# A decoder step with block-sparse attention: weight pairs one ahead, w_out loads ahead of the last V, and head 7 moved into the tail

## The chip, the core and the metric

The kernel runs on one NeuronCore of one Trainium2 chip, as one program. The metric is the device time of that program in microseconds, the median of several runs. A profiled execution of the same program gives the trace; it has its own time.

## The reference, cut to what matters

One layer of a decoder is computed for 256 prompt tokens and 8 x 4 sample tokens (T = 288 columns together), all in float32, D = 2048.

```python
h = rmsnorm(x, norm1_g)
q, k, v, u = split(h @ w_in)            # 8 heads of 128; u: 1024 pooling channels
a_prompt = causal softmax attention with ALiBi over the 256 prompt tokens
a_sample = moba_sample(q, k, v, cache_k, cache_v, page_table)   # 16 pages of 128 old tokens a sequence,
                                        # top 3 of 8 blocks by q . mean(K), plus the sequence's own new tokens
p = pool_mixer(u, ...)                  # causal means over 2, 4, 8, 16 rows, then w_pool
x = x + concat(a, p) @ w_out
x = x + (silu(h2 @ w_gate) * (h2 @ w_up)) @ w_down              # h2 = rmsnorm(x, norm2_g)
y = rmsnorm(x, norm_f_g)
```

The new K and V rows, the pooling history and y are the outputs.

## The kernel before

All activations stand transposed: 128 channels on the partitions, 288 tokens in the columns. A weight tile of 128 x 1024 float32 is split into a high part (ScalarE, `hi`, L564, tile `w_hi`) and a low part (VectorE, `lo`, L818, tile `w_lo`, instruction at L821), and each product is three matmuls, high by high, high by low, low by high (L1378 to L1380 in `w_tile`). Raw tiles go through four slots `w_raw`; SP issues the load of tile n only when tile n - 4 has been used (`load`, L397, with `slot_free`). Every engine follows an order written out by hand, and SP is one queue, too: an issue that waits holds up all that is behind it.

The work stands in this order.
- Q: 16 tiles of w_in make the queries. `replicate_q` (L1431, matmuls at L1436) then spreads the sample queries, VectorE copies them into `qrep` and `qr`.
- Eight steps i = 0 to 7, one for each sample sequence, of four quads j = 0 to 3 of four pages; n = 4 i + j. A quad's K pages are transposed by VectorE (`turn_k`, L854), and TensorE makes the logits (`logits`, L1478, matmuls at L1491). At the step's end VectorE scales them (`scaled_logits`, L909); `block_sums` (L1442) adds over heads, `select_blocks` (L929) picks the blocks, `joint_max`, the exponent (`softmax_exp`, L609) and `p_turned` (L1454) follow in the next step's quad 0, and the values of step i - 1 are made in the quads of step i (`values`, L1464, matmuls at L1473, V pages in two buffers `vpage`). `combine` (L1502) adds a step's output over heads from `osb`, which ScalarE (`osb_low`) and VectorE (`osb_high`, L970) copy.
- In steps 0 to 5 each quad also computes two tiles of w_in for K, V and U, a pair (`kvu_tile`, L1495; 48 tiles, 24 pairs). Four tiles fill two banks, which `take_block` (L964) empties into `z`.
- In steps 6 and 7 each quad computes one prompt head h = 4 (i - 6) + j (`head_logits`, `head_turned`, `head_values` on TensorE at L1522, L1534, L1541; matmuls at L1530 and L1531, L1544 and L1545; `head_exp`, `head_hi` on ScalarE; `head_max`, `head_probs`, `head_lo` on VectorE), and pooling mixers r follow heads by `MIX_AT` (`mixer`, L1548, matmuls at L1557; `mixed`, L660). `own_logits` (L1561) makes the sample tokens' logits on their own new keys. All heads share the banks HB[0] and HB[1].
- The tail: 16 tiles of the pooling half of w_out (`w_out_pool`, L1636), and between them the last step's softmax, its values and the row blocks of K, V and U, which TensorE transposes (`rows_turned`, L1511, at L1384) and ScalarE and VectorE copy (`rows_out`, L626 and L976). Then the attention half of w_out and the SwiGLU stage with its three weights.

SP's queue (L386) issues, for each n: K quad n + 2, when logits(n) are done; a V quad, when the values two quads before are done; and the pair n + 2. V quads 30 and 31 come behind the last of these, and then w_out tiles 4 to 15:

```python
                if n == NQUADS * NB - 2:
                    load_out_pool(range(4))

            load_v(NQUADS * NB - 2)
            load_v(NQUADS * NB - 1)
            load_out_pool(range(4, 16))
```

Of the kernel before, what the change touches and what calls it, by code (L numbers as in the profile page):

```python
# [26 lines left out]
ACT = mybir.ActivationFunctionType  # L27
AX = mybir.AxisListType

P = 128  # L30
# [45 lines left out]
MIX_AT = {2: (0, 1), 3: (2,), 4: (3,), 5: (4,), 6: (5,), 7: (6, 7)}  # L76
# [91 lines left out]
def step_program(nc, A, O, at):  # L168
    ctx = ExitStack()
    with ctx:  # L170
# [216 lines left out]
        def _(sp):  # L387
# [167 lines left out]
        def _(act):  # L555
# [44 lines left out]
            def hi_kvu(i, j):  # L600
                if i < KVU_STEPS:
                    for k in (2 * j, 2 * j + 1):
                        hi(tile_at(T_KVU + 8 * i + k))
# [29 lines left out]
            def head_logits(h):  # L633
                act.wait_ge(a_in, h + 1)
                if h >= 2:
                    act.wait_ge(pt2_in, h - 1)
                elif h == 0:
                    act.wait_ge(w_used, T_KVU + KVU_TILES)
                nc.scalar.activation(px[:, h % 2, :], HB[0][:, 0:384], ACT.Copy, scale=SCALE).then_inc(a_out, 1)
# [8 lines left out]
            def head_turned(h):  # L648
                act.wait_ge(pt2_in, h + 1)
                if h >= 2:  # L650
                    act.wait_ge(po_in, h - 1)
                copy(ptp[:, h % 2, :], HB[1][:, 0:384] if h < H - 1 else bank[4][:, 0:384]).then_inc(pt2_ready, 1)

            def head_hi(h):
                act.wait_ge(po_in, h + 1)
                if h == 0:
                    act.wait_ge(vtok_stored, 32)
                copy(hh[:, h, 0:TP], (HB[0] if h < H - 1 else bank[5])[:, 0:TP]).then_inc(po_hi, 1)
# [23 lines left out]

            for i in range(KVU_STEPS, NB):
                for j in range(NQUADS):
                    h = NQUADS * (i - KVU_STEPS) + j
                    if j == 0:
                        save_comb(i - 2)
                        if h == 0:
                            softmax_exp(i - 1)
                            softmax_turned(i - 1)  # L690
                            rows_out(0)
                            rows_out(2)
                        head_logits(h)
                        if h:
                            head_turned(h - 1)
                            softmax_exp(i - 1)
                            softmax_turned(i - 1)
                            head_hi(h - 1)
                    else:
                        head_logits(h)  # L700
                        head_turned(h - 1)
                        head_hi(h - 1)
                    for r in MIX_AT.get(h, ()):
                        mixed(r)
                    if j == NQUADS - 1:
                        osb_low(i - 1)
                    if h < H - 1:
                        head_exp(h)
# [105 lines left out]
        def _(dve):  # L814
# [38 lines left out]

            def turn_k(i, j, pages_=range(4)):  # L854
# [104 lines left out]
            def lo_kvu(i, j):  # L959
                if i < KVU_STEPS:  # L960
                    for k in (2 * j, 2 * j + 1):
                        lo(tile_at(T_KVU + 8 * i + k))

# [37 lines left out]
            def head_lo(h):  # L1001
                dve.wait_ge(po_hi, h + 1)
                V.tensor_tensor(hl[:, h, 0:TP], (HB[0] if h < H - 1 else bank[5])[:, 0:TP],
# [48 lines left out]
            for i in range(KVU_STEPS):  # L1052
                lo_kvu(i, 0)
# [17 lines left out]
                take_block(2 * i + 1)  # L1071
# [4 lines left out]
            for i in range(KVU_STEPS, NB):  # L1076
                for j in range(NQUADS):
                    h = NQUADS * (i - KVU_STEPS) + j
                    if j == 0:
                        select_blocks(i - 1)  # L1080
                        if h:
                            head_max(h)
# [18 lines left out]
                    if h < H - 1:  # L1101
                        head_probs(h)
# [15 lines left out]

            select_blocks(NB - 1)
# [246 lines left out]
        def _(pe):  # L1366
# [155 lines left out]
            def head_logits(h):  # L1522
# [7 lines left out]
                PE.matmul(HB[0][:, 0:P], z[:, ZQ + h, 0:P], z[:, ZK + h, 0:P], start=True, stop=True)  # L1530
                PE.matmul(HB[0][:, P:384], z[:, ZQ + h, P:TP], z[:, ZK + h, 0:TP], start=True,  # L1531
# [37 lines left out]

            replicate_q()  # L1570
            for i in range(KVU_STEPS):
# [5 lines left out]
                kvu_tile(8 * i)  # L1577
                if i:
                    joint_max(i - 1)
                kvu_tile(8 * i + 1)  # L1580
                if i:
                    p_turned(i - 1)
                for j in range(1, NQUADS):
# [3 lines left out]
                    kvu_tile(8 * i + 2 * j)  # L1587
                    kvu_tile(8 * i + 2 * j + 1)
# [3 lines left out]
            for i in range(KVU_STEPS, NB):  # L1592
                for j in range(NQUADS):
                    h = NQUADS * (i - KVU_STEPS) + j
                    logits(i, j)
                    if j == 0:
                        block_sums(i - 1)
                        combine(i - 2)
                        if h == 0:
                            joint_max(i - 1)  # L1600
                            p_turned(i - 1)
                            pe.wait_ge(z_ready, 24)
                            for n in range(4):
                                rows_turned(n)
                            head_logits(h)
                        else:
                            head_logits(h)
                            pe.wait_ge(y_sc, 3)
                            head_turned(h - 1, HB[1])
                            joint_max(i - 1)  # L1610
                            p_turned(i - 1)
                            pe.wait_ge(a_out, h + 1)
                            head_values(h - 1, HB[0])
                    else:
                        head_logits(h)
                        if h == 1:
                            pe.wait_ge(tok_dve, 2)
                        elif h >= 3:
                            pe.wait_ge(y_sc, MIX_AT[h - 1][-1] + 1)
                        if h == 6:  # L1620
                            pe.wait_ge(so_taken, 1)
                        head_turned(h - 1, HB[1])
                        values(i - 1, j - 1)
                        pe.wait_ge(a_out, h + 1)
                        head_values(h - 1, HB[0])
                        if j == NQUADS - 1:
                            values(i - 1, j)
# [8 lines left out]
            def w_out_pool(k):  # L1636
# [4 lines left out]
                elif k == 1:  # L1641
                    pe.wait_ge(y_sc, 8)
# [23 lines left out]
            pe.wait_ge(own_ready, 1)  # L1666
            turn(bank[4][0:32, 0:32], so[:, :, :].rearrange("p b k -> p (b k)"), 32).then_inc(pTo_in, 1)
# [124 lines left out]
```

## Time and profile before

| what | us |
|---|---|
| median of 3 runs (lowest, highest) | 1513.01 (1512.33, 1513.9) |
| profiled execution, its own time | 1517.43 |
| its span in the trace | 1515.6 |
| TensorE busy in the span | 1413.9 (93%) |
| VectorE, ScalarE, GpSimd busy | 890.4, 503.2, 109.1 |
| mean granted TensorE clock | 0.974 |
| mean transfer rate of the span | 221 GB/s |

The span reaches from the first to the last instruction of the profiled execution. Its time is that of the program, with what lies around the span. The busy shares are means over stages of different kinds: TensorE is busy for 897.0 of the last 915 us, and for 471.7 of the 540 us between 60 and 600 us. The change is in those 540 us. A start in a row counts from the start of the span.

### The profile page before, as it was taken

To read this page: it belongs to the slowest core of one execution; us is meant where nothing else is said; L and a number is where in the kernel's file an instruction comes from. 1 tells how busy PE (TensorE), PEld (TensorE's weight loads), DVE (VectorE), ACT (ScalarE), POOL (GpSimd) and SP (SyncE) were. 2 spreads that over 40 slices of the span, in tenths; PEclk is the share of its full clock that TensorE was granted. 3 is DMA by queue.
4 is the path that set the end of the run, shared out by engine and by line. 5 is a ranking of instruction groups with operands and counts; after the bars stand their busy time and mean duration, and the time that the engine had idled before them with its cause. 6 is when DMAs were issued, how large, how long until landed. Compare 5 with 4: busy or idle time off the path is not lost.

```text
span 1515.6 us, 34216 instructions
## 1 busy us (share of the span) xinstructions
PE 1413.9 (93%) x13918; PEld 1310.1 (86%) x13918; DVE 890.4 (59%) x1319; ACT 503.2 (33%) x666; POOL 109.1 (7%) x184
## 2 busy tenths in 40 slices
PE   6988999989778779999999999999999999999986
PEld 5977776767545559999999999999999999999986
DVE  4768777666865334764646464646464646464635
ACT  4312112211222222563333333333333333333333
POOL 2108600000000000220000000000000000000003
PEclk9999999999997979999999999999999999999998
DMA  5788999999996555565555555555555555555541
GB/s 181 260 311 278 390 402 401 400 396 396 389 411 205 189 160 176 185 187 167 167 165 166 166 166 166 166 166 166 166 166 165 165 165 164 165 164 167 165 134 63
DMA packets 164280, 334.42 MB, mean 221 GB/s; under 512 B 10223, under 2 KB 54440, under 8 KB 163599
## 3 DMA queue, kind: packets, MB, share of 16 engines
q1 hardware_dynamic: 164183, 333.06, 65.6%
q8 instruction: 69, 1.13, 0.3%
q14 instruction: 28, 0.23, 0.0%
HBM read 328.10 MB, written 5.27 MB: 220 GB/s over the span
## 4 chain that ended last, share of the span: by engine, by line
PE 77%; SPq 12%; DVE 5%; issue 3%; DMA 2%; ACT 1%; POOL 0%; POOLq 0%; ACTq 0%; DVEq 0%
PE banks L1378 23%; PE banks L1379 23%; PE banks L1380 23%; SPq L411 4%; SPq L415 4%; PE banks L1491 3%; SPq L433 2%; PE banks L1384 2%; DVE kpage L858 2%; PE banks L1473 1%; DMA vpage<-in_cache_v 1%; SPq L403 1%; DMA vec<-in_pool_scale 1%; DMA w_raw<-in_w_out 1%; DVE w_lo L821 0%
## 5 line engine op out<-in xcount | busy, mean ns | idle before, releaser
L821 DVE TENSOR_TENSOR w_lo<-w_raw,w_hi 128x1024 fp32r<-128x1024 f32 x360 | 440.7, 1230 | 445.4 <-ACT w_hi L559 444.8
L1378 PE MATMUL banks<-hh,w_hi 128*128 128x288 f32 x2176 | 648.4, 298 | 8.9 <-DVE w_lo L821 7.7
L1379 PE MATMUL banks<-hl,w_hi 128*128 128x288 f32 x2176 | 646.2, 297 | 0.0
L1380 PE MATMUL banks<-hh,w_lo 128*128 128x288 f32 x2176 | 643.8, 296 | 0.2 <-issue 0.2
L559 ACT ACTIVATE w_hi<-w_raw 128x1024 fp32r<-128x1024 f32 x360 | 378.8, 1058 | 704.1 <-PE banks L1380 461.5
L1378 PEld LDWEIGHTS banks<-hh,w_hi 128*128 128x128 f32 x2176 | 412.5, 190 | 28.8 <-issue 19.8
L1379 PEld LDWEIGHTS banks<-hl,w_hi 128*128 128x128 f32 x2176 | 412.7, 190 | 0.1
L1380 PEld LDWEIGHTS banks<-hh,w_lo 128*128 128x128 f32 x2176 | 411.3, 189 | 0.0
L1378 PE MATMUL banks<-ah,w_hi 128*128 128x288 f32 x704 | 208.4, 296 | 9.5 <-DVE af L1234 5.4
L1380 PE MATMUL banks<-ah,w_lo 128*128 128x288 f32 x704 | 209.1, 297 | 0.0
L1379 PE MATMUL banks<-al,w_hi 128*128 128x288 f32 x704 | 208.9, 297 | 0.0
L858 DVE STREAM_TRANSPOSE kpage<-kpage 128x1024 f32<-128x1024 f32 x128 | 150.4, 1218 | 14.3 <-DMA kpage<-in_cache_k 13.7
L1378 PEld LDWEIGHTS banks<-ah,w_hi 128*128 128x128 f32 x704 | 134.0, 190 | 9.9 <-issue 5.6
L1379 PEld LDWEIGHTS banks<-al,w_hi 128*128 128x128 f32 x704 | 134.0, 190 | 0.0
L1380 PEld LDWEIGHTS banks<-ah,w_lo 128*128 128x128 f32 x704 | 133.8, 190 | 0.0
L1491 PE MATMUL banks<-kpage,qr 32*32 32x256 f32 x4096 | 96.0, 414 | 17.0 <-DVE kpage L858 14.2
L1491 PEld LDWEIGHTS banks<-kpage,qr 32*32 32x32 f32 x4096 | 62.5, 107 | 45.2 <-DVE kpage L858 17.6
L1473 PE MATMUL banks<-vpage,pT 128*32 128x512 f32 x512 | 63.4, 615 | 10.9 <-DMA vpage<-in_cache_v 10.9
L1310 POOL COPY ssq<-sq 128x288 f32<-128x288 f32 x3 | 1.6, 523 | 954.8 <-ACT sq L576 954.8
L1190 DVE TENSOR_TENSOR xT<-xT,banks 128x288 f32<-128x288 f32 x176 | 67.7, 446 | 0.0
L1473 PEld LDWEIGHTS banks<-vpage,pT 128*32 128x32 f32 x512 | 17.2, 142 | 38.5 <-issue 26.3
L1313 POOL TENSOR_TENSOR ssq<-ssq,sq 128x288 f32<-128x288 f32 x45 | 42.9, 954 | 53.7 <-ACT sq L576 49.1
(182 smaller groups left out, 651.5 us busy)
## 6 DMA issues: line engine op xcount, KB each, us to landing
kpage<-in_cache_k SPq DMA_DIRECT2D x128, 512.0 KB, 8.1
vpage<-in_cache_v SPq DMA_DIRECT2D x128, 512.0 KB, 7.1
w_raw<-in_w_gate SPq DMA_DIRECT2D x88, 512.0 KB, 3.7
w_raw<-in_w_up SPq DMA_DIRECT2D x88, 512.0 KB, 3.7
w_raw<-in_w_down SPq DMA_DIRECT2D x88, 512.0 KB, 3.7
w_raw<-in_w_in SPq DMA_DIRECT2D x64, 512.0 KB, 9.6
w_raw<-in_w_out SPq DMA_DIRECT2D x32, 512.0 KB, 4.0
xs<-in_x_prompt SPq DMA_DIRECT2D x2, 1024.0 KB, 7.4
```

Source lines behind the costliest of these rows:

```text
L411: idx = sp.value_load(pages[0:1, bass.ds(e, 1)], min_val=0, max_val=pool.shape[0] - 1)
L415: sp.dma_start(kpage[:, n % 2, g, :], page(ck, n // NQUADS, 4 * (n % NQUADS) + g)).then_inc(k_in[n % 2][g], 16)
L559: return nc.scalar.activation(out, in_, ACT.Copy)
L821: V.tensor_tensor(w_lo[:, s, :], w_raw[:, s, :], w_hi[:, u, :].bitcast(F32), ALU.subtract).then_inc(lo_ready, 1)
L858: V.transpose(kpage[:, n % 2, g, :], kpage[:, n % 2, g, :]).then_inc(k_turned, 1)
L1190: ins = V.tensor_tensor(xT[:, m0 + m, :], xT[:, m0 + m, :], bank[4 * quad + m][:, 0:T], ALU.add)
L1313: G.tensor_tensor(ssq[:, :], ssq[:, :], sq[:, c % 2, :], ALU.add).then_inc(sq_added, 1)
L1378: PE.matmul(o, wh, xh[:, c, :], start=start and i == 0, stop=False)
L1379: PE.matmul(o, wh, xl[:, c, :], start=False, stop=False)
L1380: last = PE.matmul(o, wl, xh[:, c, :], start=False, stop=stop and i == len(chunks) - 1)
L1473: last = PE.matmul(OB[x][32 * g:32 * g + 32, :], pT[:, g, bass.ds(j, 32, 4)], vpage[:, n % 2, g, 512 * x:512 * x + 512], start=j == 0, sto ...
L1491: last = PE.matmul(S[32 * x:32 * x + 32, a, :], qr[32 * a:32 * a + 32, at_:at_ + 32], keys, start=j == 0 and c == 0, stop=j == NQUADS - 1 ...
```

## The change

Pairs of w_in tiles: pair 0 is made ahead of `replicate_q`, and each quad n of steps 0 to 5 then makes pair n + 1 where it made pair n; SP issues pair n + 3 where it issued pair n + 2, with pair 2 ahead of the loop. VectorE's `take_block` moves one place. The loads of w_out tiles 4 to 6 move ahead of V quads 30 and 31. In step 7, quad 0 has no prompt head; quads 1 to 3 have heads 4 to 6; head 7 is made in the tail, with its logits and values in bank 4 and its turned probabilities in bank 5. The mixers follow heads 2 to 6 instead of 2 to 7.

```diff
+HEAD_AT = (0, 1, 2, 3, None, 4, 5, 6)
-MIX_AT = {2: (0, 1), 3: (2,), 4: (3,), 5: (4,), 6: (5,), 7: (6, 7)}
+MIX_AT = {2: (0, 1), 3: (2,), 4: (3,), 5: (4, 5), 6: (6, 7)}
 # SP
             load_v(1)
+            load_kvu(4)
+            load_kvu(5)
...
-                for k in (2 * n + 4, 2 * n + 5):
+                for k in (2 * n + 6, 2 * n + 7):
...
+            load_out_pool(range(4, 7))
             load_v(NQUADS * NB - 2)
             load_v(NQUADS * NB - 1)
-            load_out_pool(range(4, 16))
+            load_out_pool(range(7, 16))
 # ScalarE
+            hi_kvu(0)
             for i in range(KVU_STEPS):
-                hi_kvu(i, 0)
+                hi_kvu(4 * i + 1)
...
                 for j in range(1, NQUADS):
-                    hi_kvu(i, j)
+                    hi_kvu(4 * i + j + 1)
...
-                    h = NQUADS * (i - KVU_STEPS) + j
+                    h = HEAD_AT[NQUADS * (i - KVU_STEPS) + j]
...
-            head_exp(H - 1)
+            head_logits(H - 1)
+            head_turned(H - 2)
+            head_hi(H - 2)
             hi_out(0, 1)
             save_comb(NB - 2)
+            head_exp(H - 1)
             softmax_exp(NB - 1)
 # VectorE
                 if k == 12:
                     turn_k(0, 0)
+                    lo_kvu(0)
...
-                lo_kvu(i, 1)
+                take_block(2 * i)
+                lo_kvu(4 * i + 2)
                 turn_k(i, 2)
-                take_block(2 * i)
-                lo_kvu(i, 2)
+                lo_kvu(4 * i + 3)
                 turn_k(i, 3)
-                lo_kvu(i, 3)
+                take_block(2 * i + 1)
+                lo_kvu(4 * i + 4)
                 scaled_logits(i)
                 pad_q(i + 1)
                 turn_k(i + 1, 0)
-                take_block(2 * i + 1)
...
                         select_blocks(i - 1)
-                        if h:
-                            head_max(h)
                         turn_k(i, 1, range(2))
...
-                    if h < H - 1:
-                        head_probs(h)
+                    if h is None:
+                        continue
+                    head_probs(h)
                     if h:
                         head_lo(h - 1)
                     if j == NQUADS - 1:
                         osb_high(i - 1)
...
+            head_max(H - 1)
+            head_lo(H - 2)
             select_blocks(NB - 1)
             lo_out(0)
             head_probs(H - 1)
 # TensorE
+            kvu_pair(0)
             replicate_q()
             for i in range(KVU_STEPS):
                 logits(i, 0)
...
-                kvu_tile(8 * i)
+                kvu_tile(8 * i + 2)
                 if i:
                     joint_max(i - 1)
-                kvu_tile(8 * i + 1)
+                kvu_tile(8 * i + 3)
...
                     if i:
                         values(i - 1, j - 1)
-                    kvu_tile(8 * i + 2 * j)
-                    kvu_tile(8 * i + 2 * j + 1)
+                    kvu_pair(4 * i + j + 1)
...
             block_sums(NB - 1)
+            head_logits(H - 1)
+            pe.wait_ge(y_sc, 8)
+            head_turned(H - 2, HB[1])
             combine(NB - 2)
+            head_values(H - 2, HB[0])
             w_out_pool(0)
             joint_max(NB - 1)
-            head_turned(H - 1, bank[4])
+            head_turned(H - 1, bank[5])
             w_out_pool(1)
-            head_values(H - 1, bank[5])
+            pe.wait_ge(a_out, H)
+            head_values(H - 1, bank[4])
             p_turned(NB - 1)
...
             pe.wait_ge(own_ready, 1)
+            pe.wait_ge(mix_ready, H)
```

## Rows read from the trace of the kernel before

**Rows 1.** Busy time by stretch; last columns are granted clock, DMA share, GB/s.
```profile
84.30:88.00 3.70, 3.67 (x8) 2.52 (x8) 0.00 (x0) 1.06 (x1) 0.00 (x0) 0.54 0.95 335
165.00:405.00 240.00, 218.78 (x3563) 170.58 (x3561) 174.80 (x272) 46.15 (x60) 15.49 (x32) 0.97 1.04 401
```

**Rows 2.** Waits of 526 to 545 us: who waited for whom, us in total, times, longest.
```profile
ACT w_hi L559 <- DMA w_raw<-in_w_out: 25.4, 2, 24.8
```

**Rows 3.** SP's issues of 520 to 535 us: start, us, what, how many.
```profile
523.01 8.40 SPq L433 DMA_DIRECT2D vpage<-in_cache_v  x8
```

**Rows 4.** Chain of waits, 496 to 552 us: start, us, what.
```profile
496.69 0.14 PE banks L1447 x2
...
502.00 0.37 PE banks L1378
...
505.42 0.12 PE banks L1452 x2
...
531.45 7.84 DMA w_raw<-in_w_out
...
543.93 0.58 PE banks L1378
...
549.55 1.88 PE banks L1473 x16
```

**Rows 5.** TensorE in order of time, 526.9 to 549 us.
```profile
541.12 1.11 PE L1384 MATMUL banks<-tab,z 128*128 128x128 f32 x4 [13.81 <-ACT ktok L559]
```

**Rows 6.** Chain of waits, 80 to 104 us.
```profile
81.42 1.56 DVE z L889 x4
...
84.33 3.68 PE banks L1436 x8
...
89.78 3.63 PE banks L1491 x123
...
100.50 2.69 PE banks L1491 x117
```

**Rows 7.** ScalarE in order of time, 56 to 134 us.
```profile
78.74 1.06 ACT L559 ACTIVATE w_hi<-w_raw 128x1024 fp32r<-128x1024 f32 x1 [2.03 <-DMA w_raw<-in_w_in]
```

**Rows 8.** VectorE in order of time, 380 to 600 us.
```profile
448.85 0.23 DVE L948 TENSOR_SCALAR dm<-tab,mx 128x4 f32<-128x4 f32 x1
...
451.67 2.36 DVE L858 STREAM_TRANSPOSE kpage<-kpage 128x1024 f32<-128x1024 f32 x2
...
454.18 2.36 DVE L858 STREAM_TRANSPOSE kpage<-kpage 128x1024 f32<-128x1024 f32 x2
...
500.64 1.22 DVE L821 TENSOR_TENSOR w_lo<-w_raw,w_hi 128x1024 fp32r<-128x1024 f32 x1
```

**Rows 9.** Chain of waits, 460 to 500 us.
```profile
462.00 3.20 PE banks L1491 x120
```

**Rows 10.** Chain of waits, 436 to 462 us, the first quad of the last step.
```profile
439.89 1.18 PE banks L1557 x4
...
445.29 0.36 PE banks L1447 x2
445.65 3.05 PE banks L1507 x16
448.69 0.73 PE banks L1530 x2
449.42 0.58 PE banks L1531 x2
...
456.70 0.85 PE banks L1544 x2
457.56 0.43 PE banks L1545 x2
```

**Rows 11.** TensorE in order of time, 493.5 to 502.2 us.
```profile
498.24 1.94 PE L1507 MATMUL banks<-osb,tab 128*32 128x128 f32 x16 [1.43 <-ACT osb L559]
```

**Rows 12.** ScalarE in order of time, 380 to 560 us.
```profile
491.85 0.39 ACT L559 ACTIVATE hh<-banks 128x256 fp32r<-128x256 f32 x1 [2.19 <-PE banks L1545]
```

More of the change, by code:

```diff
@@ L598, in _, with hi_kvu @@
                 hi(tile_at(4 + k))
[L600 to L603, printed above, removed]
+            def hi_kvu(pair):
+                if 2 * pair < KVU_TILES:
+                    for k in (2 * pair, 2 * pair + 1):
+                        hi(tile_at(T_KVU + k))
             def save_comb(b):
@@ L651, in head_turned @@
                     act.wait_ge(po_in, h - 1)
-                copy(ptp[:, h % 2, :], HB[1][:, 0:384] if h < H - 1 else bank[4][:, 0:384]).then_inc(pt2_ready, 1)
+                copy(ptp[:, h % 2, :], HB[1][:, 0:384] if h < H - 1 else bank[5][:, 0:384]).then_inc(pt2_ready, 1)
             def head_hi(h):
@@ L657, in head_hi @@
                     act.wait_ge(vtok_stored, 32)
-                copy(hh[:, h, 0:TP], (HB[0] if h < H - 1 else bank[5])[:, 0:TP]).then_inc(po_hi, 1)
+                copy(hh[:, h, 0:TP], (HB[0] if h < H - 1 else bank[4])[:, 0:TP]).then_inc(po_hi, 1)
             def mixed(r):
@@ L684, in _ @@
                 for j in range(NQUADS):
-                    h = NQUADS * (i - KVU_STEPS) + j
+                    h = HEAD_AT[NQUADS * (i - KVU_STEPS) + j]
                     if j == 0:
                         save_comb(i - 2)
[L688 to L693, printed above, removed]
-                        if h:
[L695 to L700, printed above, removed]
+                        softmax_exp(i - 1)
+                        softmax_turned(i - 1)
+                    if h is None:
+                        continue
+                    if h == 0:
+                        rows_out(0)
+                        rows_out(2)
+                    head_logits(h)
+                    if h:
                         head_turned(h - 1)
@@ L706, in _ @@
                         osb_low(i - 1)
-                    if h < H - 1:
-                        head_exp(h)
+                    head_exp(h)
             def hi_out(*ks_):
@@ L852, in x_taken, with lo_kvu @@
                 V.tensor_copy(xT[:, c, :], XB[c % 3][:, 0:T]).then_inc(x_ready, 1)
+            def lo_kvu(pair):
+                if 2 * pair < KVU_TILES:
+                    for k in (2 * pair, 2 * pair + 1):
+                        lo(tile_at(T_KVU + k))
             def turn_k(i, j, pages_=range(4)):
@@ L1052, in _ @@
             for i in range(KVU_STEPS):
-                lo_kvu(i, 0)
+                lo_kvu(4 * i + 1)
                 if i:
@@ L1100, in _ @@
                             turn_k(i + 1, 0)
-                    if h < H - 1:
-                        head_probs(h)
+                    if h is None:
+                        continue
+                    head_probs(h)
                     if h:
@@ L1529, in head_logits @@
                     pe.wait_ge(mix_ready, h - 1)
-                PE.matmul(HB[0][:, 0:P], z[:, ZQ + h, 0:P], z[:, ZK + h, 0:P], start=True, stop=True)
-                PE.matmul(HB[0][:, P:384], z[:, ZQ + h, P:TP], z[:, ZK + h, 0:TP], start=True,
+                out = HB[0] if h < H - 1 else bank[4]
+                PE.matmul(out[:, 0:P], z[:, ZQ + h, 0:P], z[:, ZK + h, 0:P], start=True, stop=True)
+                PE.matmul(out[:, P:384], z[:, ZQ + h, P:TP], z[:, ZK + h, 0:TP], start=True,
                           stop=True).then_inc(a_in, 1)
@@ L1568, in own_logits, with kvu_pair @@
                 last.then_inc(so_in, 1)
+            def kvu_pair(pair):
+                if 2 * pair < KVU_TILES:
+                    kvu_tile(2 * pair)
+                    kvu_tile(2 * pair + 1)
+            kvu_pair(0)
             replicate_q()
@@ L1598, in _ @@
                         combine(i - 2)
[L1599 to L1621, printed above, removed]
+                        joint_max(i - 1)
+                        p_turned(i - 1)
+                    if h == 0:
+                        pe.wait_ge(z_ready, 24)
+                        for n in range(4):
+                            rows_turned(n)
+                    if h is None:
+                        continue
+                    head_logits(h)
+                    if h == 1:
+                        pe.wait_ge(tok_dve, 2)
+                    elif h >= 3:
+                        pe.wait_ge(y_sc, MIX_AT[h - 1][-1] + 1)
+                    if h == 6:
+                        pe.wait_ge(so_taken, 1)
+                    if h:
                         head_turned(h - 1, HB[1])
+                    if j:
                         values(i - 1, j - 1)
+                    if h:
                         pe.wait_ge(a_out, h + 1)
                         head_values(h - 1, HB[0])
-                        if j == NQUADS - 1:
-                            values(i - 1, j)
+                    if j == NQUADS - 1:
+                        values(i - 1, j)
                     if 1 <= h <= 4:
@@ L1641, in w_out_pool @@
                 elif k == 1:
-                    pe.wait_ge(y_sc, 8)
+                    pe.wait_ge(pt2_ready, H - 1)
                 else:
```

14 lines of the change are left out of this document (5 added, 9 removed).

## The prediction

> **What bounds the kernel now.** I read the busy time by stretch first: from 165 to 405 us the DMA engines are busy all the time (share 1.04, 401 GB/s) [rows 1]. The stage that reads K, V and w_in is limited there by its bytes, and only an earlier start helps it. For what follows I ask of each gap of TensorE which wait ended last. The largest gap lies between w_out tile 3 and tile 4. ScalarE stands 24.8 us in front of one w_hi copy, waiting for a w_out transfer [rows 2]. SP's queue tells why: it issues the last two V quads first, from 523.01, eight pages in 8.4 us [rows 3]; only at 531.45 comes tile 4, and it lands 7.84 us later, behind them, though its slot was free when tile 0 ended at 505.42 [rows 4]. ScalarE's next row copy stands behind that w_hi, and TensorE waits 13.81 us for it [rows 5]; tile 4's matmuls start at 543.93, and V follows at 549.55 [rows 4].
>
> **Part 1: pairs one ahead (-1.0 us).** Pair 0 moves in front of replicate_q. Its second w_hi is done at 79.80 [rows 7], and VectorE now makes both w_lo (1.22 each, as in [rows 8]) before it takes the second half of Q; they end at about 81.8, where that copy started at 81.42 [rows 6]: 0.4 late. TensorE runs pair 0 directly behind Q, from 81.4; two tiles of 3.4 each (502.00 to 505.42 [rows 4]), less the start of the second, are 6.6, so until 88.0. replicate_q started at 84.33 [rows 6], so it comes 3.7 later. Its length hangs on the clock. Before, it followed an idle stretch and ran at a granted clock of 0.54 [rows 1], half speed nearly throughout, 3.68 us, and the first logits took 3.63 where those at 100.50 took 2.69 [rows 6]. With pair 0 in front I estimate 2.0 (3.68 x 0.54) and 2.7: 2.6 less. The second logits, which follow pair 1 as they followed pair 0, come 3.7 - 2.6 + 0.5 (VectorE's order, rounded up) = 1.6 later. But one more pair is loaded by then: 1.05 MB, at 401 GB/s [rows 1] 2.6 us that no longer stand in the full stage. 1.6 - 2.6 = -1.0. At the low clock it would be 3.7 + 0.5 - 2.6 = +1.6; at best, with pair 0 hidden in the old idle time, -2.6. I take -1.0, since TensorE will have been working for 20 us when replicate_q begins. The Trainium skill, "TensorE: Matmul & The Clock Gate", Part 1, says that the throttled clock is the default and activity releases it: by that rule -1.0, without it +1.6; [rows 1] shows only the case behind an idle stretch.
> Within the full stage distances stay: SP issues each K quad, V quad and pair behind the same uses as before, with the pair's number one higher. The two w_in loads moved past K quad 2 stand where SP waits anyway. take_block moves one place on VectorE and waits for a pair that ends while VectorE transposes; I cost it at nothing, and uncovered at two copies, 0.8 a time (four such took 1.56 [rows 6]).
>
> **Part 2: no head in quad 0 of the last step (-8.0 us).** Before, VectorE's selection ends at 449.08, but head 4's maximum stands in front of the K transposes: they begin at 451.67 and 454.18 [rows 8], and the second logits start only at 462.00, behind head values, own logits and a mixer [rows 9]. Now the transposes start at 449.1, two of 2.36 with the joint maximum between them: 453.9. The exponent and p_turned fit beside the second. The logits start at 453.95: -8.0. Their K pages were issued a step ago. Heads 4 to 6 and the remaining mixers now share quads 1 to 3. There TensorE waits in each quad for four K transposes, twice 2.36, and the moved mixers (1.18 [rows 10]) fit into that; in quad 2, which gets two, with 0.4 to spare. Uncovered, one mixer costs its 1.2.
>
> **Part 3: head 7 in the tail (+10.9 us).** Two things enter the path from the last mixer to w_out tile 0. First, head 6's exponent and probabilities stand on ScalarE and VectorE in front of osb_high, for which block_sums waits. Step 6 has that order already: from its mixer's end at 441.07 to the end of block_sums at 445.65 it takes 4.6 [rows 10]. Second, VectorE's selection now stands behind head_max(7) and head_lo(6), and so behind a chain: the two logit matmuls 1.3 [rows 10]; three transposes 0.5 (four at the low clock take 1.11 [rows 5]); combine, 3.05 in [rows 10] and 1.94 in [rows 11], of which I take the middle, 2.5, since the engine idles before it but not just before; head values 1.3 [rows 10]; hh 0.4 [rows 12] and VectorE's hl as much (estimate). Then, as before, the selection from 496.85 to 500.64, 3.8, and w_lo until TensorE starts, 1.4 [rows 4, 8]. Sum: 4.6 + 1.3 + 0.5 + 2.5 + 1.3 + 0.8 + 3.8 + 1.4 = 16.2. Before, the stretch took 502.00 - 496.69 = 5.3 [rows 4]: +10.9, between +9.9 (combine 1.94, head values a third shorter) and +11.5 (combine 3.05). So the new order takes back more than quad 0 gives: tile 0 starts at 502.0 - 1.0 - 8.0 + 10.9 = 503.9. The Trainium skill, same page, Part 4, says that TensorE's transposes do not count as busy for the clock; by that the combine behind them is slow and the sum 0.6 higher.
>
> **Part 4: tiles 4 to 6 ahead of the last V (-16.9 us).** Each is issued when its slot is free: 4 and 5 behind the uses of 0 and 1, 6 behind tile 2, just before values(28) lets V quad 30 go. ScalarE's queue then flows. From the end of tile 3, 541.12 - 13.81 = 527.31 [rows 5], to tile 4 it was 16.6; 1.0 of row transposes stays: -15.6. Tile 4 took 549.55 - 543.93 = 5.6, at the low clock, where tile 0 took 3.4 [rows 4]: with a small transpose that stays, -2.1. Late next is V quad 30. Its issues take half of 8.4, 4.2 [rows 3], its 2.1 MB at 401 GB/s [rows 1] 5.2: it is there some 9.4 us after values(28). TensorE needs it after values(29) 1.9 [rows 4], tile 3 3.4, transposes 1.0, tile 4 3.4 and small work: 9.9. For tile 6's bytes ahead of it I add 0.8: -16.9. Tile 7 now stands behind V quad 31: it lands some 14 us after values(28), and is needed after 23. Bounds: -17.7 without a wait for V; -12.1 if quad 30 lands 7.84 behind its last issue, as tile 4 did [rows 4], and tile 6 takes 3.5 ahead of it (4.2 + 7.84 + 3.5 - 9.9 = 5.6).
>
> **Sum.** -1.0 - 8.0 + 10.9 - 16.9 = -15.0. The profiled execution took 1517.4 (span 1515.6 and 1.8 around it) and would take 1502.4. It stands 4.4 above the median of the runs, 1513.0, which becomes **1498.0**. What lies behind moves as a whole.
>
> **The rivals.** (a) Low clock: replicate_q at half speed (+1.6 for -1.0) and the tail at its upper end (+0.6): 1501.2. For it: TensorE idles 4 us before block_sums [rows 10]. (b) V quad 30 becomes the wait, part 4 at its bound -12.1: 1502.8. For it: tile 4 landed late behind V [rows 4], now V stands behind tile 6. The Trainium skill, "DMA: Bandwidth & Descriptors", Queues, rings and completion order, says that each DMA engine consumes descriptors in ring order, which is this case; [rows 4] agrees, 7.84 us. (c) The lead does nothing, since another wait (own_ready, say) stands behind the first: parts 1 to 3 alone, +1.9: 1514.9. Against it: [rows 5] name the row copy, and all behind it in that queue waited for the same w_hi. (d) Slower: the next pair's w_lo stands on VectorE in front of scaled_logits. If that pair lands after the step's last logits, the selection, the next logits and the next K issues slip, and the DMA engines run dry: 2.6 for the pair's transfer and 2.4 for two w_lo, at six step ends 30 us: 1528. It decides from 3.0 a step end. Against it: a pair stood in the same place before, and the share was 1.04 throughout [rows 1]. (e) Start and V at their best (-2.6, -17.7): 1495.6.
>
> **How the numbers follow.** Forecast 0.58, (a) 0.18, (b) 0.12, (e) 0.05, (c) 0.04, (d) 0.03. The range, 1494.5 to 1503.5, holds all but (c) and (d) and allows for the bounds of the terms, though not all upper ones at once. About 0.2%, 3.0 us, is what can be told from no change: (c), 0.04; faster 0.93; slower 0.03.
>
> **What would show it.** Right: no wait of ScalarE over 5 us for w_out; tile 4 under 10 us behind tile 2; a granted clock near 1.0 in replicate_q; the last step's second logits 13 us behind its first, where it was 21; w_out tile 0 some 16 us behind the last mixer. Wrong: a DMA share under 1.0 from 165 to 405 us, or a wait of TensorE for vpage of over 3 us between tiles 4 and 7.

## The result, and the profile after

| | before | after |
|---|---|---|
| median of 5 runs each, us (lowest, highest) | 1513.9 (1512.33, 1516.52) | 1505.02 (1503.21, 1506.08) |
| ratio, 95% interval | | 0.9941 (0.9926 to 0.9955) |
| span of the profiled execution, us | 1515.6 | 1503.1 |
| mean granted clock in it | 0.974 | 0.977 |

The change is 8.9 us faster. The forecast was 15.0 faster, 1498.0, and its range ended at 1503.5: the direction held, the size did not. The stages are read one after the other. "Half clock" stands for a granted TensorE clock of 0.50, the lower of its two levels, and "full clock" for 1.00.

**The start.** Busy time by stretch, after, with the columns of [rows 1]; the first line is `replicate_q`, the second the full stage, the third the start of w_out tile 0.

```profile
86.60:88.60 2.00, 1.94 (x10) 1.39 (x8) 0.02 (x1) 0.00 (x0) 0.00 (x0) 1.00 0.91 363
165.00:405.00 240.00, 215.21 (x3524) 165.38 (x3523) 172.41 (x270) 44.78 (x59) 9.63 (x22) 0.97 1.04 401
503.40:506.40 3.00, 2.98 (x12) 3.00 (x13) 1.67 (x3) 0.00 (x0) 0.00 (x0) 0.50 0.00 0
```

Behind pair 0, `replicate_q` has the full clock and takes under 2 us where it took 3.68 [rows 6]. The full stage is as full as before, share 1.04 at 401 GB/s, so rival (d) is out. The third line was not foreseen: tile 0, which ran at full clock before (3.4 us, [rows 4]), has half of it for its first 3 us.

**The last step.** The chain of waits, after, 438 to 535 us: start, us, what.

```profile
441.26 4.05 PE banks L1497 x128
...
449.07 2.27 DVE kpage L867 x2
...
454.02 4.45 PE banks L1497 x128
...
486.19 1.25 PE banks L1564 x4
...
490.92 0.61 DVE osb L979
491.66 0.57 PE banks L1453 x2
...
494.34 2.77 PE banks L1513 x16
...
498.42 0.43 DVE hl L1008
...
502.15 1.14 DVE w_lo L825
503.43 0.58 PE banks L1384
```

The K transposes begin at 449.07, where [rows 8] had 451.67, and the second logits start at 453.95 (the chain takes them up at 454.02), where [rows 9] had 462.00: the step behind logits 28 is 12.7 us instead of 20.9, as forecast (13 for 21). The last mixer ends at 487.4 and tile 0 starts 16.0 later (forecast 16.2). Between them stands what the prediction listed: `osb_high`, the combine, `hl`, the selection behind it, w_lo. TensorE's own rows show how long it sat idle in front of tile 0 and, later, in front of tile 2:

```profile
503.43 0.58 PE L1384 MATMUL banks<-hh,w_hi 128*128 128x288 f32 x1 [5.45 <-DVE w_lo L825]
...
517.38 0.58 PE L1384 MATMUL banks<-hh,w_hi 128*128 128x288 f32 x1 [3.20 <-DVE w_lo L825]
```

**The w_out loads.** After, ScalarE in order of time, SP's issues, and TensorE's first V value behind tile 4.

```profile
532.36 1.05 ACT L563 ACTIVATE w_hi<-w_raw 128x1024 fp32r<-128x1024 f32 x1
542.72 1.06 ACT L563 ACTIVATE w_hi<-w_raw 128x1024 fp32r<-128x1024 f32 x1 [9.31 <-DMA w_raw<-in_w_out]
```

```profile
523.51 0.37 SPq L404 DMA_DIRECT2D w_raw<-in_w_out  x1
527.07 8.45 SPq L434 DMA_DIRECT2D vpage<-in_cache_v  x8
535.56 6.00 SPq L404 DMA_DIRECT2D w_raw<-in_w_out  x3
```

```profile
532.02 0.38 PE L1384 MATMUL banks<-hh,w_hi 128*128 128x288 f32 x1
...
535.84 0.67 PE L1479 MATMUL banks<-vpage,pT 128*32 128x512 f32 x4 [0.27 <-DMA vpage<-in_cache_v]
```

Tile 6 is issued at 523.51, ahead of the eight V pages. The wait of 13.81 us [rows 5] is gone: tile 4 starts at 532.02, 8.5 us behind the end of tile 2, and V quad 30 is late by 0.27 us. ScalarE still waits 9.31 for a w_out tile that stands behind V, as it did with 24.8 [rows 2], but it has copied two tiles ahead by then, and TensorE does not wait for it. From tile 0 to tile 7 it is 45.7 us instead of 60.8.

### The profile page after: what moved, and what is told of

Its sections match the earlier page's. It is cut to its first block, busy times and chain, and to the rows that moved or that the text cites. A ratio compares the mean times of both kernels' runs of the same rounds, so it can differ in the third digit from the quotient of the medians.

```text
span 1503.1 us, 34216 instructions
## 1 busy us (share of the span) xinstructions
PE 1413.4 (94%) x13918; PEld 1308.5 (87%) x13918; DVE 889.8 (59%) x1319; ACT 503.2 (33%) x666; POOL 109.0 (7%) x184
## 4 chain that ended last, share of the span: by engine, by line
PE 80%; SPq 9%; DVE 5%; issue 3%; DMA 2%; ACT 1%; POOL 0%; POOLq 0%; ACTq 0%; DVEq 0%
PE banks L1384 24%; PE banks L1385 23%; PE banks L1386 23%; PE banks L1497 3%; SPq L412 3%; SPq L416 3%; DVE kpage L867 2%; PE banks L1390 2%; SPq L434 2%; PE banks L1479 2%; DMA vpage<-in_cache_v 2%; SPq L404 1%; PE banks L1513 1%; DMA vec<-in_pool_scale 1%; DVE w_lo L825 0%
## 5 line engine op out<-in xcount | busy, mean ns | idle before, releaser
L867 DVE STREAM_TRANSPOSE kpage<-kpage 128x1024 f32<-128x1024 f32 x128 | 150.2, 1218 | 13.6 <-DMA kpage<-in_cache_k 13.0
L1497 PE MATMUL banks<-kpage,qr 32*32 32x256 f32 x4096 | 96.7, 417 | 18.2 <-DVE kpage L867 13.7
L1479 PE MATMUL banks<-vpage,pT 128*32 128x512 f32 x512 | 65.8, 626 | 10.9 <-DMA vpage<-in_cache_v 9.3
```

The lines of the kernel that those rows point to most:

```text
L867: V.transpose(kpage[:, n % 2, g, :], kpage[:, n % 2, g, :]).then_inc(k_turned, 1)
L1479: last = PE.matmul(OB[x][32 * g:32 * g + 32, :], pT[:, g, bass.ds(j, 32, 4)], vpage[:, n % 2, g, 512 * x:512 * x + 512], start=j == 0, sto ...
L1497: last = PE.matmul(S[32 * x:32 * x + 32, a, :], qr[32 * a:32 * a + 32, at_:at_ + 32], keys, start=j == 0 and c == 0, stop=j == NQUADS - 1 ...
```

## The experiments

Each ratio stands against runs of the kernel before on the same chip (median 1515.9 with the first four kernels, 1516.7 with the next, 1515.8 with the last). A time worked out from a ratio uses 1514.

### The parts alone

The kernel before again, and each part of the diff by itself: pairs (all edits to `kvu` and `take_block`), heads (`HEAD_AT`, `MIX_AT`, the tail), and w_out:

```diff
+            load_out_pool(range(4, 7))
             load_v(NQUADS * NB - 2)
             load_v(NQUADS * NB - 1)
-            load_out_pool(range(4, 16))
+            load_out_pool(range(7, 16))
```

The kernel before:

> The kernel before, once more, for a second trace of it. Theory T (the parts are as the two traces show, and the profiled execution of before was merely a long one): the span is some 3 us shorter, 1512, the wait of TensorE between w_out tiles 3 and 4 is again 16.6 us from end to start, and the 3 us lie elsewhere, as stretches at the low granted clock. Rival R (the wait for the w_out transfer was longer in that one execution than it is as a rule): the gap between tiles 3 and 4 is 13 us. Timed against itself, the ratio is 1.000 and its interval is the noise of this comparison.

Pairs alone:

> The pairs one ahead alone. T, from the two traces: logits(28) came 0.3 us later with the change, so +0.3 us, 1514, no difference that can be told. The forecast's own term was -1.0 us: 1513. R says nothing else here. If the start does matter by more than these, over 3 us either way, then the pairs hide a part of what is missing.

Heads alone:

> The head of the last step's quad 0 and head 7 moved, alone. T: w_out tile 0 starts 1.2 us later than before, and tiles 0 and 2 run partly at the low clock, 1.4 and 1.2 us longer than before: +1 to +4 us, 1515 to 1518. The forecast's terms (-8.0 and +10.9) give +2.9. R: the same. A rival for this part alone, that the order of heads costs nothing because the tail waits for w_out tile 4 anyway: 1513.9, no difference, since tile 4 is issued behind V quads 30 and 31, which follow values(28) and so the tail itself; this one falls if tile 2 and tile 4 both start later.

w_out alone:

> The loads of w_out tiles 4 to 6 ahead of the last V, alone. T: -13.6 in the changed kernel less +0.3 for pairs and +3.8 for heads: -17.7 us, 1496; the forecast's term was -16.9, 1497. R: the gap is 3.5 us shorter as a rule than in the profiled execution, so -13, 1501. If the heads cost nothing, -13 too, but then the run of the heads alone shows no difference.

| kernel | median us | ratio, 95% interval | in us | forecast |
|---|---|---|---|---|
| before again | 1514.29 | 0.9994 (0.9982 to 1.0006) | -0.9 | 0 |
| pairs | 1515.16 | 1.0004 (0.9993 to 1.0016) | +0.6 | -1.0 |
| heads | 1521.34 | 1.0048 (1.0033 to 1.0063) | +7.3 | +2.9 |
| w_out | 1499.11 | 0.9895 (0.9879 to 0.991) | -15.9 | -16.9 |

The three sum to -8.0, near the -8.9 of the whole, so no interaction is needed. The w_out loads are the gain, and they alone beat the changed kernel. The heads are where the forecast fell: 4.4 of some 7 us. Their forecast lies outside their interval (+5.0 to +9.5 us); those of the pairs (-1.1 to +2.4) and of w_out (-18.3 to -13.6) lie inside theirs.

Of what was expected before these four: the second trace of the kernel before spans 1512.8 us and has the wait of 16.6 between tiles 3 and 4 again, so theory T held there and rival R is out. The heads came out above T's +1 to +4, with tile 0 1.8 us longer but tile 2 not longer at all, and w_out between T's -17.7 and R's -13.

Where do they lose? I measured the stretches of the last step in every trace: three with the heads moved (heads alone, the change, the change again) and six with them in place (before, before again, pairs, w_out, w_out again, pairs and w_out).

| stretch, us | heads in place (mean) | heads moved (mean) | difference | forecast |
|---|---|---|---|---|
| logits 28 to logits 29 | 18.4 to 20.9 (19.5) | 12.7 to 13.0 (12.8) | -6.7 | -8.0 |
| logits 29 to the last mixer's end | 33.0 to 35.0 (34.2) | 32.8 to 33.5 (33.2) | -1.0 | 0 |
| last mixer's end to tile 0 | 5.3 (5.3) | 16.0 to 16.8 (16.3) | +11.0 | +10.9 |
| tile 0 to tile 7, w_out loads late | 59.5 to 60.8 (60.0) | 62.6 | +2.6 | 0 |
| tile 0 to tile 7, w_out loads ahead | 42.7 to 43.1 (42.9) | 45.7 | +2.8 | 0 |

Up to tile 0 the sum is +3.2 for +2.9 (differences of the unrounded means); the tail's term is right to 0.1. What the forecast did not have lies behind tile 0: 2.6 to 2.8 us. For the heads alone that makes 5.8 of the measured 7.3; the other 1.5 stand in none of these stretches. They are within the interval, and the plain medians of the two kernels stand only 5.5 us apart. The -8.0 for quad 0 was too large by 1.3, for a reason that TensorE's rows show: first the kernel before as profiled, then the same program again.

```profile
445.58 3.12 PE L1507 MATMUL banks<-osb,tab 128*32 128x128 f32 x16
448.62 0.80 PE L1530 MATMUL banks<-z 128*128 128x128 f32 x2
```

```profile
445.00 1.93 PE L1507 MATMUL banks<-osb,tab 128*32 128x128 f32 x16
446.87 0.49 PE L1530 MATMUL banks<-z 128*128 128x128 f32 x2
```

The same sixteen matmuls take 3.12 or 1.93 us, by the granted clock (0.57 from 446 to 450 us in the first, 1.00 over the same work in the second). The execution that the prediction read had the slow one there, and its quad 0 took 20.9 us where the mean of six is 19.5. Of the other five, one had these matmuls slow, too (2.88 us, in w_out again), and took 20.9; four had them at full clock and took 18.4 to 19.1.

### The order of the tail

Three kernels take the change and reorder its tail, to see whether its length is the chain on VectorE that the prediction named. In the first, VectorE copies `osb_high(6)` before head 6's probabilities:

```diff
+                    if j == NQUADS - 1 and i == NB - 1:
+                        osb_high(i - 1)
                     head_probs(h)
                     if h:
                         head_lo(h - 1)
-                    if j == NQUADS - 1:
+                    if j == NQUADS - 1 and i < NB - 1:
                         osb_high(i - 1)
```

> The changed kernel with one thing moved: in the last quad VectorE copies osb_high(6) ahead of head 6's probabilities. Theory (the tail's new length is a chain of two things that stand on VectorE in front of work that is ready): block_sums starts right behind the last mixer, some 4 us earlier; head 6's turned probabilities, which wait for VectorE's probabilities at 490.6 us, come only 2.9 earlier, and so does w_out tile 0: 1502.1 us against 1505.0. Rival (the extra time of the heads is not in the order of the tail but in low-clock stretches and in three crowded quads): block_sums comes earlier, tile 0 by less than 1 us, and the time is that of the changed kernel, 1505.

Measured: 1502.75 us (1500.73 to 1505.33), ratio 0.9912 (0.9894 to 0.993), which overlaps that of the change. The execution that was profiled, 1505.33, is the longest of the six. The rival was right about tile 0: it starts 15.5 us behind the last mixer, not 16.0, and still at half clock. TensorE's waits in this kernel, of 490 to 505 us:

```profile
492.24 0.80 PE L1539 MATMUL banks<-z 128*128 128x128 f32 x2 [3.42 <-DVE hl L1008]
504.19 0.58 PE L1386 MATMUL banks<-hh,w_hi 128*128 128x288 f32 x1 [5.45 <-DVE w_lo L825]
```

With `block_sums` out of the way, head 7's logits wait 3.42 us for head 5's `hl`, which VectorE makes behind the same head 6 probabilities. My expectation had looked at the turned probabilities alone and left out the logits in front of them in TensorE's order.

In the second, only the selection moves:

```diff
+            select_blocks(NB - 1)
             head_max(H - 1)
             head_lo(H - 2)
-            select_blocks(NB - 1)
             lo_out(0)
```

> The changed kernel with VectorE's block selection of the last step put ahead of head 7's maximum and head 6's hl, nothing else. Theory (the selection, 3.3 us, stands behind a chain through TensorE and ScalarE that it does not need): it runs beside TensorE's combine and head values; hl stays at 498.4, w_hi of tile 0 ends near 499.3, and the 1.4 us from there to TensorE's start put tile 0 at 500.7 where it was 503.4: 1502.3 us. Rival (low clock and crowded quads): tile 0 moves by less than 1 us, time 1505.

Measured: 1499.73 us (1498.71 to 1504.0), ratio 0.9899 (0.9879 to 0.9918). TensorE's wait ahead of tile 0, and the busy time of the tile's first 3 us:

```profile
500.42 0.37 PE L1384 MATMUL banks<-hh,w_hi 128*128 128x288 f32 x1 [2.77 <-DVE w_lo L825]
```

```profile
500.40:503.40 3.00, 2.98 (x22) 3.00 (x23) 1.85 (x4) 0.59 (x4) 0.00 (x0) 1.00 0.00 0
```

Tile 0 starts 13.4 us behind the last mixer, 2.6 less than in the change (expected 2.7). And as TensorE idles 2.77 us before it instead of 5.45, the tile has full clock: 22 matmuls in 3 us instead of 12, 3.4 us for the tile instead of 4.8. So the selection behind `hl` cost 2.6 by itself and 1.4 by the clock behind the longer gap. All traces agree on that clock: in the four with 5.45 or 5.46 us of idle time in front of tile 0 (the change twice, heads alone, `osb_high` first) it is 0.50 in the tile's first 3 us, and in the ten with 0.16 to 2.77 us it is 1.00. The time fell by 5.3, from one comparison to another, where 2.7 were expected. The traces have it in the 2.6 ahead of tile 0 and 2.7 between tiles 0 and 7 (43.0 for 45.7): 1.4 in tile 0 and most of the rest in tile 2, which took 5.0 for 6.1.

The third has both moves, and the w_hi copies, the first w_lo and the joint maximum ahead of head 6's `hh` and `hl`:

```diff
 # ScalarE
-            head_hi(H - 2)
             hi_out(0, 1)
+            head_hi(H - 2)
 # VectorE, beside osb_high as above
-            head_max(H - 1)
-            head_lo(H - 2)
             select_blocks(NB - 1)
+            head_max(H - 1)
             lo_out(0)
+            joint_max(NB - 1)
+            head_lo(H - 2)
             head_probs(H - 1)
             lo_out(1)
-            joint_max(NB - 1)
 # TensorE
             combine(NB - 2)
+            joint_max(NB - 1)
             head_values(H - 2, HB[0])
             w_out_pool(0)
-            joint_max(NB - 1)
```

> The changed kernel with both moves (osb_high(6) first, selection first), and with the two w_hi copies, the first w_lo and the joint maximum ahead of head 6's hh and hl. Theory: tile 0 then waits only for logits, three transposes, combine, head values, hh and hl behind the last mixer and head 6's probabilities, and starts near 495.8 us instead of 503.4, 7.6 earlier: 1497.4 us, some 2 below the kernel that has the w_out loads alone (1499.1) or level with it. Rival: the gap reappears behind tile 1, where the last step's softmax is awaited, and the time stays above 1502.

Measured: 1497.67 us (1495.58 to 1498.48), ratio 0.9875 (0.9855 to 0.9895), near the 1497.4 of the theory. Its chain of waits from the last mixer to tile 0:

```profile
490.90 0.34 DVE hl L1008
...
491.29 0.49 PE banks L1539 x2
...
492.97 3.05 PE banks L1515 x16
...
497.13 0.39 ACT hh L563
...
497.55 0.43 DVE hl L1008
...
498.03 0.40 PE banks L1386
```

The selection and w_lo have left the chain. Tile 0 starts 10.3 us behind the mixer, 5.7 less than in the change; the 7.6 that I expected lacked the wait for head 5's `hl`, as in the first of the three. That the time came out all the same is in part luck: the expectation did not count the clock either, and tile 0 had it in full, 3.4 us for 4.8. The tail still costs 5.0 more than before (10.3 for 5.3) where quad 0 gives 6.7, and so the gain over the w_out loads alone (0.9895, from other runs) is within the intervals.

### The gain of quad 0 without moving a head

If the second logits were late since VectorE took head 4's maximum before their K transposes, then the maximum alone need move. On the kernel with the w_out loads alone:

```diff
                         select_blocks(i - 1)
-                        if h:
-                            head_max(h)
                         turn_k(i, 1, range(2))
                         joint_max(i - 1)
                         turn_k(i, 1, range(2, 4))
                         joint_sum(i - 1)
                         if h == 0:
                             rows_out(1)
                             rows_out(3)
-                            head_max(h)
+                        head_max(h)
```

> The kernel before with the w_out loads moved, the heads where they were, and head 4's maximum put behind the K transposes of quad 0 of the last step. Theory (the second logits of the last step were late since VectorE's maximum of head 4 stood in front of their K transposes): the transposes end near 454 instead of 456.5, the joint maximum and the exponent come 2.4 earlier, and the second logits start 2.4 to 4.8 earlier: 1494.3 to 1496.7 us against 1499.1 with the w_out loads alone. Rival (the quad is held by the head's own matmuls, own logits and the mixer on TensorE, so that only taking the head out helps): logits start under 1 us earlier, 1499.

Measured: 1495.97 us (1495.51 to 1498.11), ratio 0.9871 (0.9851 to 0.9891), the lowest median of all, though the kernels at 1496.68 and 1497.67 lie within its interval. Its chain of waits in quad 0 of the last step:

```profile
448.14 2.27 DVE kpage L859 x2
...
450.68 0.82 ACT ss L612 x2
451.55 0.58 PE banks L1456 x2
...
454.37 1.80 PE banks L1565 x32
456.17 2.22 PE banks L1556 x4
458.39 3.62 PE banks L1490 x112
```

Logits 29 start 16.8 us behind logits 28 (19.5 in the mean with the maximum first), 2.7 earlier. The transposes are done at 452.9; the joint maximum between them, and so the exponent and `p_turned`, come earlier, and what is left in front of the logits is TensorE's own work: head values, own logits, a mixer. Both theories have their part: the order on VectorE held 2.7 us, TensorE's own work the remaining 4 that taking the head out gives.

### The parts beside each other

Four kernels on one chip: the change, w_out alone, pairs with w_out, and pairs with w_out and the late maximum (each diff is put together from those above).

> The changed kernel once more, beside its parts on one chip. If the parts add up (pairs +0.6, heads +7.3, w_out -15.9 us of 1514 measured alone), its ratio is 0.994, 8 to 9 us below the kernel before, and about 7 above the kernel that has the w_out loads alone.

> The kernel before with the w_out loads alone, once more beside the others. Theory (the heads cost what the w_out loads do not give): about 7 us faster than the changed kernel on the same chip, ratio to before 0.9895. Rival (the first comparison favoured it by its hour): under 4 us faster than the changed kernel.

> The kernel before with the pairs one ahead and the w_out loads, the heads where they were. The prediction's term for the pairs (-1.0 us) puts it 1.0 below the w_out loads alone; the measurement of the pairs alone (+0.6, from -1.1 to +2.4) puts it level with them. Rival: the earlier end of the full stage meets the w_out loads, and it is 2 us faster or more.

> The kernel before with the pairs, the w_out loads, and head 4's maximum behind the K transposes, the heads where they were. Theory (the order on VectorE was what made the last step's second logits late): some 3 us below the kernel with pairs and w_out loads, 1495 to 1497 us, and at least 8 below the changed kernel, without any head in the tail. Rival (the gain of 3.1 us seen with the late maximum was the clock of that hour): level with the kernel that has pairs and w_out loads, within 1.5 us.

| kernel | median us (lowest, highest) | ratio, 95% interval |
|---|---|---|
| the change | 1504.76 (1502.43, 1507.25) | 0.9927 (0.9908 to 0.9946) |
| w_out alone | 1499.54 (1498.92, 1501.33) | 0.9898 (0.9879 to 0.9918) |
| pairs, w_out | 1500.06 (1497.72, 1505.5) | 0.9896 (0.9876 to 0.9916) |
| pairs, w_out, late maximum | 1496.68 (1494.69, 1497.87) | 0.9874 (0.9849 to 0.9899) |

The change is 11.1 us below the kernel before, where 8 to 9 were expected; its interval overlaps that of the first comparison, -8.9. It is 5.2 us behind w_out alone (expected 7, rival under 4; the runs of the two do not overlap). The late maximum is worth 3.4 on top of the pairs, as it was worth 3.1 without them between two chips; in both comparisons the intervals overlap, and it is the traces that carry the reading. With the pairs, logits 29 start 18.0 us behind logits 28, not 16.8, but logits 28 took 4.05 us at low clock there, and 2.76 in the other: from their end it is 13.9 and 14.1, and 18.2 in the kernel before.

The pairs stand at +0.6, +0.5 and +0.7 us in three comparisons (alone, with w_out, with the late maximum, the last between two chips), none of which can be told from zero. In the traces step 6 starts no earlier with them: logits 24 start at 388.5 to 393.9 us (390.6 in the mean) in the eight executions with the pairs ahead, and at 389.3 to 391.2 (390.3) in the six without. The reason stands just in front of them, in the last values of step 5, for whose V pages TensorE waits; first with the pairs ahead (and the late maximum), then without (w_out alone):

```profile
385.95 3.65 PE L1476 MATMUL banks<-vpage,pT 128*32 128x512 f32 x16 [5.77 <-DMA vpage<-in_cache_v]
```

```profile
387.38 1.96 PE L1474 MATMUL banks<-vpage,pT 128*32 128x512 f32 x16 [1.79 <-DMA vpage<-in_cache_v]
```

With the lead, the last quad of step 5 has no pair left to do, and TensorE waits there for 4.0 to 6.8 us, without it for 1.6 to 3.1. The values start 1.3 us earlier in the mean (387.1 for 388.4, with 5.5 us between the earliest and the latest of the eight), but in all eight the clock falls to half before they end, and they take 2.9 to 3.7 us instead of 1.95: what the lead gives is lost to the clock behind the gap. Then a further loss shows in step 6. Busy time by stretch, columns as in [rows 1], over the logits 24, 26 and 28, with the pairs ahead (and the late maximum), and then without (w_out alone):

```profile
389.50:393.00 3.50, 3.50 (x132) 2.25 (x128) 2.87 (x3) 0.60 (x1) 0.00 (x0) 0.72 1.01 394
416.00:420.00 4.00, 4.00 (x128) 2.67 (x128) 0.88 (x3) 0.00 (x0) 0.00 (x0) 0.50 1.02 352
442.30:446.30 4.00, 4.00 (x129) 2.58 (x129) 1.64 (x5) 0.48 (x2) 0.01 (x1) 0.57 1.03 419
```

```profile
389.30:392.10 2.80, 2.80 (x134) 1.93 (x130) 2.27 (x2) 0.60 (x1) 0.00 (x0) 1.00 1.03 420
415.20:418.00 2.80, 2.80 (x129) 1.93 (x130) 0.88 (x3) 0.00 (x0) 0.00 (x0) 1.00 0.98 366
439.10:441.90 2.80, 2.71 (x129) 1.76 (x128) 0.34 (x2) 2.30 (x7) 0.80 (x1) 1.00 1.03 420
```

The 128 matmuls of a quad's logits take 2.8 us at full clock and up to 4.5 at half. Logits 26 took 3.5 or more in all eight executions with the pairs ahead and in two of the six without; logits 28 took 4.1 in six of the eight and in none of the six. From logits 24 to logits 28 it is 52.0 us in the mean with the pairs ahead, and 50.5 without. The gap at the end of step 5 and this pattern stand together in the traces; that the one sets the other as far as logits 28 is argued, and no run took the gap away.

## Why the prediction was wrong in size

**Part 1 (-1.0, measured +0.6).** The start cost less than forecast: `replicate_q` had full clock, and the second logits came 0.2 later in the mean of the traces (100.1 for 99.9), with 1.6 forecast. Of the 2.6 us of transfer that should have left the full stage, 1.3 showed in its last values, and half clock behind a longer gap took that back, so that logits 24 started where they did before. The clock in step 6 took another 1.5 in the traces. None of this can be told from zero in the run times. Rival (a) put the clock at the start, where it did no harm, and in the combine of the tail; it had it in neither of the places where it cost most. The Trainium skill, "TensorE: Matmul & The Clock Gate", Part 1, has the throttled clock as the default that activity releases; the 1.00 of `replicate_q` agrees with it.

**Part 2 (-8.0, traces -6.7, and -1.0 more in the three quads behind).** The mechanism is shown by the late maximum and by the starts of the transposes and the logits. The size came from one execution in which TensorE had half clock for the combine and head logits of just that quad. The prediction saw that its execution stood 4.4 us above the median, took all of the 4.4 off at the end, and still booked the removal of slow rows as a gain: that part of the excess was subtracted twice. The crowding of quads 1 to 3 that I priced at nothing did cost nothing.

**Part 3 (+10.9, traces +11.0).** Each step stands in the chain: `block_sums` ends 4.8 behind the mixer (4.6), the combine took 2.8 (2.5), the selection behind `hl` 3.3 (3.8). The combine was partly at half clock (0.66 in the mean), nearer the upper bound. The Trainium skill, "TensorE: Matmul & The Clock Gate", Part 4, on transposes, would give that, but an idle stretch of 4.2 us stood ahead in this case too, and in two traces of the old order (before again, pairs) the same combine took 3.5 and 3.6 us with no transposes directly in front of it; no run tells the causes apart. One reading of rows was wrong without harm: rival (a) has TensorE idle for 4 us before `block_sums` by [rows 10], but logits 28 stand in that stretch, and it idled 1.54; in the new tail, which has no such logits, it did idle 4.23.

**Part 4 (-16.9, measured -15.9, traces -17.1 and, with the heads moved, -16.9).** Right, with V quad 30 on time to 0.3 us, so rivals (b) and (c) are out.

**The step that failed** is the last sentence of the sum, "What lies behind moves as a whole", for the two terms of the heads, -8.0 and +10.9. They were to cost 2.9 us, and measured alone they cost 7.3. The tail's term was met, quad 0's was 1.3 too large, of which the three quads behind it gave 1.0 back, and the work behind tile 0 did not move as a whole: it became 2.6 to 2.8 us longer. A gap of 5.45 us in front of tile 0 left TensorE at half clock for the tile's first 3 us (4.8 us for 3.4 in the change, 5.2 in heads alone), and when the gap was 2.77 the tile had full clock. The prediction worked out that gap in Part 3 and gave its cost as time waited; it did not ask what clock the work behind it would get, though [rows 1] showed a case: half clock behind an idle stretch. So did tile 2, which in every trace, that of the kernel before among them, has half clock for most of its first 3 us behind a wait of 3.20 us. In the change tile 2 had it for longer, 6.1 us for 4.9, which is most of the rest of the 2.8. That does not simply follow from the gap in front of tile 0: tile 2 took 4.8 us in one reordered tail with that gap and 5.8 in one without, and its cause stays open.

By parts, the miss is 1.6 (pairs), 4.4 (heads) and 1.0 (w_out), and 0.9 by which the median of before came out higher than 1513.0: 7.9 against the 7.0 seen. Only the heads' part is clear of its interval.

Of what was to show it, one sign was wrong as a sign: ScalarE did wait over 5 us for w_out (9.31), harmlessly, since it waits ahead of its consumer. The wait that counts is TensorE's. The other signs of a right forecast all came true, and none of them looked behind tile 0.

## What to carry to other kernels

A gap in front of a dense stretch can cost the gap and the clock behind it: here 5.45 us of idle time in front of tile 0 cost 1.4 us more, and 2.77 did not. Price both, and when a change opens a gap, look up in the trace what the granted clock was behind gaps like it. Before a row carries a term, see that the same row has the same clock in another execution; if the execution stands above its median, ask in which rows the excess lies. And when one instruction of a helper engine stands in front of another's transposes, try moving that one first: here it gave some 3 us in each of two comparisons, and moving the whole head gave less than it cost until the tail was put in another order.

## What had not been expected of the hardware

The clock of a given stretch is not the same from run to run of one program. In the two executions of the kernel with w_out alone, logits 26 took 4.06 and 2.76 us; in the two of the kernel before, the same 16 matmuls of the combine took 3.12 and 1.93. The 21 runs of the kernel before that stood beside the first four kernels reach from 1510.6 to 1520.1 us. The mean granted clock of a run does not tell its time by itself: among the first five runs of the change the shortest, 1503.21 us, has the highest, 0.983, and the longest, 1506.08, the lowest, 0.975, but of the six later ones two with 0.976 took 1502.43 and 1507.25. A difference of a few us between two profiled executions can, in this kernel, be a matter of where the half-clock stretches lay, and the rows of both have to be compared before it is put down to the change.
